# Branch C's nine score levels stand one slot ahead, from unit 20 to unit 50, and its outputs at unit 52

## The edit

Branch C's levels move one slot ahead in `PE_LV`, from (24, 28, 33, 38, 43, 45, 47, 50, 54) to (20, 24, 28, 33, 38, 43, 45, 47, 50), and with them VectorE's `keep` and `update` at the unit after each. Branch C's outputs move from unit 56 to unit 52, and with them ScalarE's evacuation from 57 to 53. Nothing else moves; branch C's norm keeps its places from 57 on.

```diff
-AT = {..., 'A_out': 50, 'C_out': 56, ...}
+AT = {..., 'A_out': 50, 'C_out': 52, ...}
...
-PE_LV = {'A': (17, 20, 24, 28, 31, 33, 38, 43, 45), 'C': (24, 28, 33, 38, 43, 45, 47, 50, 54)}
+PE_LV = {'A': (17, 20, 24, 28, 31, 33, 38, 43, 45), 'C': (20, 24, 28, 33, 38, 43, 45, 47, 50)}
```

More of the change, by code:

```diff
@@ L119 @@
 LOAD_AT = {load: c for c, load in enumerate(LOADS)}
-AT = {'ca': 9, 'alpha': 11, 'A_vT': 14, 'A_sT': 16, 'C_sT': 30, 'C_vT': (32, 34), 'A_out': 50, 'C_out': 56, 'A_kT': 59, 'A_S': 63, 'C_kT': 68, 'C_S': 70, 'tailT': 73, 'kv': (22, 26, 35, 40, 45, 50), 'st_f': ((13, 14), (15, 16), (31, 32), (36, 37), (43, 44), (48, 48)), 'k_v': ((21, 21), (26, 26), (34, 35), (39, 40), (44, 45), (49, 50)), 'so': (24, 28, 38, 44, 47, 52), 'st': (14, 17, 33, 37, 44, 48)}
+AT = {'ca': 9, 'alpha': 11, 'A_vT': 14, 'A_sT': 16, 'C_sT': 30, 'C_vT': (32, 34), 'A_out': 50, 'C_out': 52, 'A_kT': 59, 'A_S': 63, 'C_kT': 68, 'C_S': 70, 'tailT': 73, 'kv': (22, 26, 35, 40, 45, 50), 'st_f': ((13, 14), (15, 16), (31, 32), (36, 37), (43, 44), (48, 48)), 'k_v': ((21, 21), (26, 26), (34, 35), (39, 40), (44, 45), (49, 50)), 'so': (24, 28, 38, 44, 47, 52), 'st': (14, 17, 33, 37, 44, 48)}
 EARLY_AT = {'A_abs': 7, 'A_ln': 9, 'A_ls': 9, 'A_exp': 10, 'A_k': 11, 'A_f': 10, 'C_z': 10, 'C_ln': 15, 'C_ls': 16, 'C_f': 19, 'conv': (9, 10, 14, 15), 'conv_hi': 18, 'conv_lo': 19, 'A_qs': 15, 'C_qs': 17}
```

## The program it belongs to

```
S_t = diag(f_t) S_{t-1} + k_t v_t^T        # state, four heads
o_t = S_t^T q_t                            # A: dk 128, C: dk 64, dv 128
y   = rmsnorm(o) * gain * silu(g)
merged = sig(m_a) * (y_a @ w_br_a) + sig(m_b) * (y_b @ w_br_b) + sig(m_c) * (y_c @ w_br_c)
```

## The kernel as it stood

| | us |
|---|---|
| median of 3 runs | 1452.62 |
| lowest and highest | 1451.72, 1453.42 |
| profiled execution, its own time | 1452.93 |
| its span | 1451.1 |
| TensorE matmul busy | 1431.5 |
| VectorE busy | 923.0 |
| ScalarE busy | 807.7 |

### Profiler output for the unedited kernel

One profiled execution on the slowest core, in us unless ns is written; L12 is line 12 of the kernel. 1 busy time (PEld: TensorE's weight loads), 2 busy tenths in 40 slices (PEclk: granted clock), 3 DMA queues, 4 the chain that ended last, 5 costly groups with the idle time before them and its releaser, 6 DMA issues.

```text
span 1451.1 us, 33412 instructions
## 1 busy us (share of the span) xinstructions
PE 1431.5 (99%) x14126; PEld 1369.3 (94%) x14126; DVE 923.0 (64%) x1572; ACT 807.7 (56%) x1337; POOL 87.5 (6%) x131
## 2 busy tenths in 40 slices
PE   6999999999999999999999999999999999999998
PEld 4999999998999999999999999999999999999998
DVE  3655446788875687555576545577798677755553
ACT  2553435887666466444464444468866755644543
POOL 1030000001110110000000000000111002000000
PEclk9999999999999999999999999999999999999999
DMA  9988897698994669788668888776999558775661
GB/s 340 287 253 271 248 272 196 169 259 245 244 243 145 183 186 289 216 248 252 193 189 267 278 278 256 193 192 189 263 249 270 166 153 222 218 233 166 173 190 41
DMA packets 460038, 323.77 MB, mean 223 GB/s; under 512 B 11219, under 2 KB 435707, under 8 KB 459890
## 3 DMA queue, kind: packets, MB, share of 16 engines
q1 hardware_dynamic: 452240, 299.96, 70.8%
q0 software_dynamic: 6880, 20.41, 5.2%
q10 hardware_dynamic: 770, 1.27, 0.2%
HBM read 313.29 MB, written 8.37 MB: 222 GB/s over the span
## 4 chain that ended last, share of the span: by engine, by line
PE 92%; DVE 3%; ACT 2%; SPq 1%; DMA 1%; issue 1%; DVEq 0%; ACTq 0%
PE bank L492 28%; PE bank L493 27%; PE bank L494 27%; PE bank L678 4%; SPq L550 1%; DVE wlo L457 1%; PE bank L841 1%; DMA first<-in_w_ada 1%; PE bank L869 1%; PE bank L888 1%; ACT whi L449 0%; PE bank L910 0%; PE bank L689 0%; DMA raw<-in_w_in 0%; PE bank L845 0%
## 5 line engine op out<-in xcount | busy, mean ns | idle before, releaser
L457 DVE TENSOR_TENSOR wlo<-raw,whi 128x1024 fp32r<-128x1024 f32 (+1 forms) x436 | 518.3, 1203 | 346.9 <-ACT whi L449 346.2
L492 PE MATMUL bank<-hH,whi 128*128 128x264 f32 x2048 | 587.9, 287 | 0.3 <-DVE wlo L457 0.3
L493 PE MATMUL bank<-hL,whi 128*128 128x264 f32 x2048 | 581.3, 284 | 0.1
L494 PE MATMUL bank<-hH,wlo 128*128 128x264 f32 x2048 | 580.9, 284 | 0.0
L449 ACT ACTIVATE whi<-raw 128x1024 fp32r<-128x1024 f32 (+1 forms) x436 | 442.2, 1033 | 187.2 <-PE bank L494 175.5
L492 PEld LDWEIGHTS bank<-hH,whi 128*128 128x128 f32 x2048 | 386.0, 188 | 13.7 <-issue 12.2
L493 PEld LDWEIGHTS bank<-hL,whi 128*128 128x128 f32 x2048 | 386.4, 189 | 0.0
L494 PEld LDWEIGHTS bank<-hH,wlo 128*128 128x128 f32 x2048 | 384.5, 188 | 0.2 <-issue 0.2
L492 PE MATMUL bank<-hidH,whi 128*128 128x264 f32 x704 | 201.4, 286 | 0.0
L494 PE MATMUL bank<-hidH,wlo 128*128 128x264 f32 x704 | 200.4, 285 | 0.0
L493 PE MATMUL bank<-hidL,whi 128*128 128x264 f32 x704 | 199.8, 284 | 0.0
(11 more groups left out here) (323 smaller groups left out, 1658.6 us busy)
## 6 DMA issues: line engine op xcount, KB each, us to landing
raw<-in_w_ffn_in SPq DMA_DIRECT2D x176, 512.0 KB, 4.9
raw<-in_w_in SPq DMA_DIRECT2D x120, 512.0 KB, 5.5
ring<-in_w_ada SPq DMA_DIRECT2D x96, 512.0 KB, 6.6
raw<-in_w_ffn_out SPq DMA_DIRECT2D x64, 512.0 KB, 4.9
raw<-in_w_ada SPq DMA_DIRECT2D x32, 512.0 KB, 4.3
raw<-in_w_ffn_out SPq DMA_DIRECT2D x32, 384.0 KB, 4.8
first<-in_w_ada SPq DMA_DIRECT2D x16, 512.0 KB, 12.4
raw<-in_w_out SPq DMA_DIRECT2D x16, 512.0 KB, 5.2
```

The costliest lines, as they stand in the source:

```text
L457: nc.vector.tensor_tensor(wlo[:, s, 0:w], raw[:, r, 0:w], whi[:, s, 0:w].bitcast(F), ALU.subtract).then_inc(lo_done, 1)
L492: nc.tensor.matmul(out, a, rh, start=start, stop=False)
L493: nc.tensor.matmul(out, a, rl, start=False, stop=False)
L494: return nc.tensor.matmul(out, b, rh, start=False, stop=stop)
```

## Forecast, written ahead of the run

TensorE was taken to bound the kernel, its matmuls covering 99% of the span. Terms -0.2 - 0.55 + 0.2 + 0.5 - 1.25 + 3.1 = +1.8 on 1452.93 gave 1454.7, median 0.3 lower: 1454.4 us; 8-in-10 range 1451.0 to 1457.0.

## Measured

The kernel needs nearly the same time, 0.15% more.

The changed kernel takes 1454.66 us (median of 17 runs, 1453.44 to 1457.8), the kernel before on the same chip 1452.59 (17 runs, 1451.72 to 1455.71): a ratio of 1.0015, interval 1.0008 to 1.0022. That is 0.15% slower, inside the 0.2% that the prediction calls no change, and 0.3 us from its 1454.4. The profiled execution has a span of 1452.1 for 1451.1.

The account below looks back on a forecast made before the run.

Parts of the forecast that it names:

- What bounds the kernel, and work that only moves: TensorE bounds; reordering can give back at most 2.8 us; moved levels and outputs cancel, busy times unchanged.
- C's gate and VectorE after unit 20: Unit 20: C's decay is ready 2.5 us early; VectorE's C step fits a 1.77 idle gap: cost 0.
- The bank of unit 21, the break of 54: Unit 21's late fourth group goes, -0.55 us; unit 54 loses a break between unit and small matmuls, -0.2.
- The wait at unit 33: TensorE's wait for VectorE before branch A's level shifts along with its chain: 0 (0 to -0.25).
- Level at unit 47: C's level there follows a longer VectorE step with little slack: +0.2 us for both layers (0 to +0.4).
- Spread: Unit 55: C's output evacuation ahead of A's root delays VectorE's reciprocal, so TensorE waits: +0.5 us (0 to +1.5).
- Instruction blocks: TensorE stalls when its next 256 instructions are late: two old stalls go, -1.25; three close boundary pairs cost +3.1.
- Long fetches: Rival: a block takes 5.0 us at all three places, 5.7 for 3.1, giving 1457.0; chance 0.2.
- Fetches hidden: Rival: new instruction fetches cost nothing and the old stalls go, giving 1451.3; chance 0.12.
- Stalls change place: Rival: new blocks cost what the old did, and the tight places hold: -0.75, 1451.9; chance 0.15.
- ScalarE's queue: Rival, unit 53: a late weight tile holds the split before A's root 0.8 to 1 a layer, 1456.3; chance 0.1.
- A gain: Rival: every late start of both layers goes and nothing comes, -2.8 and -0.2, giving 1449.6; chance 0.05.

Follow-up runs that it names:

- Run 1: The changed kernel with branch C's outputs left at unit 56, its nine levels still moved ahead: 1453.6 us, ratio 1.0008.
- run 2: The changed kernel with 48 spare semaphore increments on TensorE's queue in the first FFN of layer 0: 1460.29 us, ratio 1.0056.
- run 3: The changed kernel with 96 spare semaphore increments on TensorE's queue in the first FFN of layer 0: 1455.57 us, ratio 1.0018.
- run 4: The kernel before with 176 spare semaphore increments on TensorE's queue in the first FFN of layer 0: 1456.46 us, ratio 1.0032.
- run 6: The changed kernel with 256 spare increments on TensorE's queue, units 4 to 17 of layer 0's first FFN: 1454.72 us, ratio 1.0015.
- run 7: The kernel before with 160 spare TensorE increments ahead of layer 0's mixer, 245 in all ahead of layer 1's: 1451.07 us, ratio 0.9989.

## Afterwards

### Why the prediction was right

The time is that of the forecast case, and the mechanism is the forecast one: old block stalls go, new ones of 3 to 4 us come. Which blocks stall, and how long each, was in good part wrong, so that the closeness of the number is partly luck. By its own steps:

**What bounds the kernel, and work that only moves:** right. The counts are equal and the moved steps cancel in the unit starts. "Busy times unchanged" holds for VectorE and ScalarE, but TensorE's fell by 2.6, with the same records; its ends are modelled, and I read nothing from it beyond more idle time.

**C's gate and VectorE after unit 20:** right. No level waits at unit 20, and VectorE's step (322.89, four copies) fills the 1.77 gap of the earlier trace rows with the split behind it at 324.82, for which nobody waited.

**The bank of unit 21, the break of 54:** right to 0.1.

**The wait at unit 33:** mis-sized. I took 0, as chain and wait shift together. It fell by 0.11 in layer 0 and 0.44 in layer 1, twice my bound of 0.25. Why layer 1 gains more was not tested. **Level at unit 47:** 0.1 for 0.2. **Spread:** 0.42 for 0.5; the queue that I built up for ScalarE (root out at 442.5, reciprocal at 444.4) ran from 0.6 later, with TensorE later too. Run 1 shows that it hangs on the outputs.

**Instruction blocks:** the mechanism is shown by runs 2, 3, 4, 6 and 7. That each of the 112 packets is a block of 256 of TensorE's instructions was an estimate from 252 matmuls and weight loads a packet; the runs bear it out. 48 and 96 increments on TensorE's queue leave 112 packets, 176, 245 and 256 make 113, and 256 leave every stall at its place. "One queue moves instructions" is not right: the page of the kernel before lists 36 packets of instructions on another queue, q14, too. They stay 36 with run 6's 256 increments, whose page has

```profile
q8 instruction: 113, 1.85, 0.5%
...
q14 instruction: 36, 0.29, 0.1%
```

Whose instructions q14 moves no run shows. Of the terms, unit 22 of layer 0 was mis-sized, 1.92 for 0.7, above my bound of 1.5; unit 28 of layer 1 was 0.93 for 1.7; unit 33 of layer 0 was 0 for 0.7, and a stall at unit 35 of layer 1 was missed. The errors offset each other, and 3.6 for 3.1 is partly luck.

Two steps failed. One is the list: "three pairs of new boundaries lie close". The trace of the changed kernel has seven such pairs in its mixers, 2.3 to 5.1 us apart; of the four that I missed, that of units 33 and 35 in layer 1 (5.1 apart, within my own bound of 6.2) cost 0.74, and the other three (3.6 to 4.7 apart) cost nothing. The other is the size. Of the bounds of 2.6 to 6.2 for a wait I took 5.4, 3.3 and 3.7. At unit 20 it was the high end: the block before began inside the levels (317.24), its successor's packet started 3.5 after that, and TensorE could go on 6.2 after it; the two boundaries were also 4.4 apart and not 4.7. At unit 33 of layer 1 the same figures are 3.2 and 5.8 (from 1070.04). At unit 28 the packet started 0.8 after, and the wait was 3.2. Unit 33 of layer 0 began at ordinary pace (362.44), the packet started in the same moment, and 2.5 us later its block was there just as TensorE wanted it: for these two "the low end" was right, and the terms taken were above it. What decides is when the packet starts: from there to the late start it was 2.2 to 2.7 us in every case. Beginning inside levels is not enough for a late packet, as unit 28 and unit 24 of the kernel before (0.2 after the first instruction) show; what holds a packet back stays open.

**The rivals.** Long fetches came nearest to deciding: one of 6.2 us was real, but only two of the four boundaries in question had it. Fetches hidden: wrong as a forecast. By count new blocks mostly cost nothing: three of the changed kernel's 112 packets have a late start behind them. Those three cost 3.6 us, though. That the old stalls go, which its 1451.3 takes in, was right. Stalls change place: true of the places, not of the sum, which rose by 2.1. ScalarE's queue: no late weight tile came. A gain: of the late starts that lay beside a moved step all went or shrank (0.32 of idle time is left at unit 33 of layer 0), and 3.6 came.

### What to carry to other kernels

On TensorE count instructions as well as time: in the changed kernel unit 20's two bursts of small matmuls, side by side, are 256 instructions in 1.35 us (317.04 to 318.39), and the block wanted next was there 6.2 after its predecessor's first instruction. Instructions added or moved shift the later boundaries, so that a stall far from the edit may come or go: 48 increments in the first FFN of layer 0 brought one of 3.5 in unit 34 of layer 1. When a late start names "issue", look for the instruction packet ahead of it, here by 2.2 to 2.7 us; run 2 shows that the row can also name an engine that was done before, and the 0.5 of "issue" at L1077, near the end of the program, stands in every run wherever the boundaries are, and is no block. A few dozen free increments on the queue tell in one run whether it is a block. They can take the stall away, or, as 48 did, bring longer ones. Before a step is moved on an engine that has idle time, look at what it will be queued behind: VectorE was idle for 4 us and still late.

### What the runs showed of the hardware that was not expected

- From the start of an instruction packet to the late start behind it was 2.2 to 2.7 us at all stalls, of which the packet itself is 0.9 to 1.2. From the first instruction of a block to the start of its successor's packet it took, in the changed kernel, from -0.8 to 0.9 at most ordinary places of the levels' stretch and 2.9 to 3.8 inside most levels, but 0.7 to 1.3 in those of unit 28 in all the traces, and 1.1 in those of unit 20 in run 2. Why these differ stays open: the changed kernel's window of 1048.9 to 1049.7, in unit 28, has as high a DMA share (0.97) as unit 20's has (1.00).
- A stall of 1.92 left the granted clock at 1.00 (changed kernel, unit 22), and so did one of 2.02 in run 3; those of 2.36 and 3.54 in run 2, of 2.41 in run 3 and of 3.5 in run 4 were each followed by matmuls at a granted clock of 0.50 or 0.51. The windows behind the one in run 3:

```profile
334.00:336.00 2.00, 1.75 (x8) 1.75 (x9) 2.00 (x7) 0.62 (x2) 0.13 (x1) 0.51 1.06 399
336.00:338.00 2.00, 2.00 (x13) 2.00 (x13) 2.00 (x5) 0.80 (x1) 0.77 (x1) 0.64 0.69 225
```

- The place of block boundaries alone, with the same schedule and work, moved the kernel before from 1451.07 to 1456.46, 0.37%, and the changed one from 1454.7 to 1460.3. That is more than the change itself did.
